# Eight of the last ninety weight blocks loaded as two transfers of unequal partition counts

## The chip, the cores and the metric

The kernel runs on all 8 cores of one Trainium2 chip, each core with its own share of the work and no exchange between them. The time is the device time in microseconds (us) of the slowest core.

## The reference

One decoder block on x of 512 tokens by 2048 channels, float32. Two branches, block-sparse attention (a) and chunkwise retention (b), run beside each other and are merged by gates; then the output projection, and a second gated branch:

```python
h = rms_norm(x, g_mix[i])
proj = h @ w_in[i]
...
y_a = y_a.reshape(B, S, D_A).astype(x.dtype) * jax.nn.silu(z_a)
...
y_b = y_b.reshape(B, S, D_B).astype(x.dtype) * jax.nn.silu(z_b)
merged = jax.nn.sigmoid(g_a) * (y_a @ w_a[i]) + jax.nn.sigmoid(g_b) * (y_b @ w_b[i])
x = x + merged @ w_out[i]
hp = rms_norm(x, g_ple[i])
x = x + jax.nn.sigmoid(hp @ w_ple_gate[i]) * (p[i] @ w_ple_proj[i])
...
return rms_norm(x, g_final)
```

The keys and values of all 512 tokens are needed by every token; the queries, gates and projections only for a core's own tokens.

## The kernel before

**Tiling.** Each core owns 64 of the 512 tokens and reads all the weights itself. The weights, and the parts of x that serve all tokens, come as one stream of 302 blocks. A block is 128 partitions x 1024 float32, so 4 KB for each partition and 512 KB in all. Its number in the stream is `s`, 0 to 301.

**Kinds of blocks.** `keys` (key projections of all tokens), `xT` and `xn` (x itself, transposed or not), `fold` and `val` (keys and values of attention and retention), and `own`: 128 rows of a weight matrix times the core's 64 tokens. The last 96 blocks, 206 to 301, are all `own`: units a0, a1, b0, b1 (the projections `w_a` and `w_b`), out0, out1 (`w_out`), and last gate0, gate1a, gate1b (`w_ple_gate`), of which gate1b's blocks 298 to 301 come at the very end. For an `own` block TensorE does two products of 64 x 512 (gate1a and gate1b: four of 64 x 256), lines L816 and L817.

**Landing places.** A block lands in one of 37 slots of SBUF, named `raw`. SyncE (SP) issues all loads of the stream in one fixed order, `QUEUE`. `LANDS` says for each block its slot and what must have been done with the slot's former content; SP waits for that on a semaphore (`step_done`, which TensorE counts up after each step, or `ctx_done` and others), and then issues the load at L743. Each slot has one semaphore, `raw_landed`, which a load raises by 16 when it has landed; whoever reads a block calls `raw_wait` first. Nothing but SP's order and these waits paces the stream. The stream's loads share SP's queue with a few small ones (`load` entries), of which `g_sb` (2 partitions) is the only one in the last ninety blocks.

**The end.** After the last block TensorE closes the sums of gate1b, ScalarE takes the tanh (L1173), VectorE adds and squares (L1391, L1394, L1398), TensorE sums over partitions (L1086), the root follows (L1269, L1509), then the scaling (L1274, L1512) and two stores of the output from SP and ScalarE (L771, L1276).

The table `UNEVEN` of the change names blocks by `s`. Block 212 is a0's seventh, 224 the third of b0, 236 the seventh of b1, 248 the third of out1, 260 the fifteenth of out0, 272 the third of gate0, 282 gate1b's first and 290 gate0's thirteenth. Behind 290 eleven more blocks follow.

Of the kernel before, what the change touches and what calls it, by code (L numbers as in the profile page):

```python
# [7 lines left out]
P = 128  # L8
# [312 lines left out]
STREAM = [e for e in PLAN if e[0] in BLOCKS]  # L321
# [89 lines left out]
            ((order[:i], s) for order in [[e[1] for e in QUEUE if e[0] in BLOCKS]] for i, s in enumerate(order))}  # L411


def own_positions(core):

    tile, i = np.arange(OWN) // PER, np.arange(OWN) % PER
    return P * (TT - 1 - tile) + PER * core + PER - 1 - i
# [32 lines left out]
def hybrid_block(nc, w_stream, x_t, x_n, x_tok, p_own, cols, g_final, rel_bias, c_onehot, c_mask, c_turn, c_turn_own,  # L450
# [128 lines left out]
    with ExitStack() as ctx:  # L579
# [7 lines left out]
        def sem(name):  # L587
            return ctx.enter_context(nc.semaphore(name))

        raw_landed = {slot: sem(f"raw_landed{slot}") for slot in sorted({slot for slot, _ in LANDS.values()})}  # L590
        gains_landed, row_landed, own_turned = sem("gains_landed"), sem("row_landed"), sem("own_turned")
        eyes_made, bias_in_landed, turn_landed = sem("eyes_made"), sem("bias_in_landed"), sem("turn_landed")
        gap_made, table_landed, rows_landed = sem("gap_made"), sem("table_landed"), sem("rows_landed")
# [50 lines left out]
        def raw_of(s):  # L644
            return raw[LANDS[s][0]][:, :]

        def landing(s):
            return raw_landed[LANDS[s][0]], 16 * LANDINGS[s]

        def raw_wait(eng, s):  # L650
            semaphore, value = landing(s)
            eng.wait_ge(semaphore, value)

        def acc_of(unit):
            return bank[ACC[UNITS[unit][0]]]
# [50 lines left out]
        def _(sp):  # L706
            def slot_empty(former):
                if former is None:
                    return
                kind, i = former  # L710
                if kind == "step":
                    sp.wait_ge(step_done, i + 1)
                elif kind == "scores_a":
                    sp.wait_ge(scores_a_done, i + 1)
                elif kind == "ctx":
                    sp.wait_ge(ctx_done, 2 * (i + 1))
                elif kind == "x_rms":
                    sp.wait_ge(x_mean_done, 1)
                elif kind == "unit_turn":
                    sp.wait_ge(unit_turned, i)  # L720
                elif kind == "k_sum":
                    sp.wait_ge(k_rotated, i)
                elif kind == "queries":
                    sp.wait_ge(scores_b_done, PAIRS)
                    sp.wait_ge(step_done, W_OF["fold", KT - 1] + 1)
                else:
                    sp.wait_ge(lo_ready, SPLIT_OF[kind, i] + 1)
                    if kind == "xT":
                        sp.wait_ge(x_squared, i + 1)

            for e in QUEUE:
                kind = e[0]
                if kind in BLOCKS:
                    s = e[1]
                    slot_empty(LANDS[s][1])
                    if kind == "xT":
                        src = x_t[e[2]]
                    elif kind == "xn":
                        src = x_n[e[2] - TURNED]
                    else:  # L740
                        src = w_stream[W_OF[(kind,) + e[2:]]]
                    semaphore, _ = landing(s)
                    sp.dma_start(raw_of(s), src).then_inc(semaphore, 16)  # L743
                elif kind == "load":
                    what = e[1]
                    if what == "gains":
                        sp.dma_start(cols_sb[:, :], cols).then_inc(gains_landed, 16)
                    elif what == "halves":
                        sp.dma_start(halves_sb[:, :], c_halves).then_inc(halves_landed, 16)
                    elif what == "x_tok":  # L750
                        sp.dma_start(x_row[:, :, :], x_tok).then_inc(row_landed, 16)
                    elif what == "bias":
                        sp.dma_start(rel_sb[:, :], rel_bias).then_inc(bias_in_landed, 16)
                        sp.dma_start(onehot[:, :], c_onehot).then_inc(bias_in_landed, 16)
                        sp.dma_start(mask_row[:, :], c_mask).then_inc(bias_in_landed, 16)
                        sp.dma_start(p_sb[:, :, :], p_own).then_inc(p_landed, 16)
                    elif what == "turn":
                        sp.dma_start(turn_sb[0:P // 2, 0, :], c_turn[0]).then_inc(turn_landed, 16)
                        sp.dma_start(turn_sb[P // 2:P, 1, :], c_turn[1]).then_inc(turn_landed, 16)
                        sp.dma_start(turn_own[:, :, :], c_turn_own).then_inc(turn_landed, 16)  # L760
                    elif what == "bias_table":
                        sp.wait_ge(bias_stored, 16)
                        for head in range(NH):
                            sp.dma_start(table[head * PER:(head + 1) * PER, :],
                                         bass.AP(bias_row, head * REV, [[1, PER], [1, S]])).then_inc(table_landed, 16)
                    elif what == "g_rows":

                        sp.wait_ge(p_a_turned, TT)
                        sp.dma_start(g_sb[:, :, :].rearrange("p u c -> p (u c)"), g_final).then_inc(rows_landed, 16)
# [34 lines left out]
        def _(pe):  # L804
# [18 lines left out]
            def own_step(s, u, k):  # L823
# [18 lines left out]
                if operand == "x1" and k in (0, steps // 2):  # L842
                    pe.wait_ge(x1_f_ready, 1 if k == 0 else 2)
                raw_wait(pe, s)
                st = {"h": h, "p": p_sb, "y_a": y_a, "y_b": y_b, "m": m_f, "x1": x1_f}[operand]
                if name in ("gate1a", "gate1b"):
# [23 lines left out]
            def fold_step(s, ft):  # L870
                acc = fold_banks[ft % 2]
                if ft == 0:
                    pe.wait_ge(q_a_ready, 1)

                    pe.wait_ge(*emptied["z_a"])
                elif ft == 1:

                    pe.wait_ge(q_rotated, 1)
                else:
                    pe.wait_ge(qk_lo_ready, ft - 1)  # L880
                raw_wait(pe, s)
                part = raw_of(s).rearrange("p (h w f) -> p h w f", h=NH, w=2)
                for head in range(NH):
                    for w in range(2):
                        mm = pe.matmul(acc[w * OWN:(w + 1) * OWN, head * OWN:(head + 1) * OWN], part[:, head, w, :],  # L885
                                       q_a[:, head, :], start=head == 0, stop=head == NH - 1)
                mm.then_inc(step_done, 1)
# [723 lines left out]
```

## Time and profile before

| | |
|---|---|
| median of 3 runs | 504.08 us (503.6 to 523.44) |
| the profiled execution's own time | 504.49 us |
| its span, first to last instruction | 502.8 us (slowest core; 500.1 to 502.8 over the eight) |
| TensorE busy | 466.3 us, 93% |
| VectorE, ScalarE busy | 119.8 us, 122.4 us |
| bytes read from HBM by the core | 159.63 MB, 319 GB/s over the span |

The profile covers one core, the slowest; the eight differ by 2.7 us. "DMA" in its rows is the mean busy share of the core's 16 DMA engines, and "GB/s" what they moved together. The granted TensorE clock is given as a share of 2.4 GHz. A busy TensorE is no proof that it is the bound, since a matmul's record includes time in the pipeline.

### The profile page before, as it was taken

Reading aid. Unit: us, or ns where it says so; the run is one execution under the profiler, and the core shown is the slowest. Engines: PE = TensorE matmul, PEld = TensorE weight load, DVE = VectorE, ACT = ScalarE, POOL = GpSimd, SP = SyncE. Lnnn points to the kernel's source line nnn. Section 1 sums busy time; section 2 is a strip of 40 time slices with the busy share of each in tenths; the row PEclk is TensorE's granted clock in tenths of the full one; section 3 lists DMA queues with packets and bytes.
Section 4 is the critical chain, followed back from the end, with each engine's and each line's share of the span. In section 5 each row is a group of like instructions: output and inputs, shape, how many; then the busy total and the mean of one; then the engine's idle time right before and its main releaser. Section 6 shows DMA issues by size and latency. Waiting matters only on the chain.

```text
span 502.8 us, 7222 instructions; the slowest of 8 cores (500.1 to 502.8 us)
## 1 busy us (share of the span) xinstructions
PE 466.3 (93%) x3066; PEld 280.5 (56%) x3066; DVE 119.8 (24%) x197; ACT 122.4 (24%) x211; POOL 18.8 (4%) x19
## 2 busy tenths in 40 slices
PE   0999999999999997999999989999998999998764
PEld 0856573663556555676666638888886333333322
DVE  2636504902201044322122450000101011020012
ACT  4535517212201051212122042222224000011013
POOL 5000000260000000000000000000000000000000
PEclk9999999999999999999999999999999999999997
DMA  8999999999999999999999999999999999999991
GB/s 233 329 328 329 317 343 322 325 336 337 326 311 344 340 307 340 338 332 315 318 338 337 328 317 341 342 306 335 336 341 307 342 340 321 330 319 344 323 307 59
DMA packets 44935, 160.64 MB, mean 320 GB/s; under 512 B 5300, under 2 KB 5558, under 8 KB 44904
## 3 DMA queue, kind: packets, MB, share of 16 engines
q1 hardware_dynamic: 44744, 159.91, 97.0%
q8 instruction: 24, 0.39, 0.3%
q10 hardware_dynamic: 160, 0.28, 0.1%
q14 instruction: 7, 0.06, 0.1%
HBM read 159.63 MB, written 0.54 MB: 319 GB/s over the span
## 4 chain that ended last, share of the span: by engine, by line
PE 77%; DMA 13%; DVE 5%; ACT 3%; issue 2%; SPq 0%; DVEq 0%; ACTq 0%
PE bank L816 28%; PE bank L806 12%; DMA raw<-in_w_stream 12%; PE bank L807 11%; PE bank L808 11%; PE bank L939 6%; PE bank L885 3%; PE bank L973 2%; ACT k_swap L1206 2%; DMA cols_sb<-in_cols 1%; DVE k_rot L1419 1%; DVE k_swap L1416 1%; PE bank L946 1%; PE bank L1010 1%; DVE slot L1305 1%
## 5 line engine op out<-in xcount | busy, mean ns | idle before, releaser
L816 PE MATMUL bank<-raw,h 128*64 128x512 f32 x256 | 117.2, 597 | 0.8 <-ACT t_gb L1160 0.8
L817 PE MATMUL bank<-raw,h 128*64 128x512 f32 x256 | 117.2, 597 | 0.0
L816 PEld LDWEIGHTS bank<-raw,h 128*64 128x64 f32 x256 | 32.2, 137 | 59.7 <-issue 58.0
L806 PE MATMUL bank<-xT_hi,slot 128*128 128x512 f32 x128 | 53.0, 414 | 12.6 <-DVE slot L1305 12.6
L807 PE MATMUL bank<-xT_lo,slot 128*128 128x512 f32 x128 | 50.9, 398 | 0.0
L808 PE MATMUL bank<-xT_hi,slot 128*128 128x512 f32 x128 | 50.6, 395 | 0.0
L816 PE MATMUL bank<-raw,x_f 128*64 128x256 f32 (+1 forms) x96 | 34.4, 483 | 10.3 <-DMA raw<-in_w_stream 10.2
L806 PEld LDWEIGHTS bank<-xT_hi,slot 128*128 128x128 f32 x128 | 24.5, 192 | 28.3 <-issue 23.4
L806 PE MATMUL bank<-weights,xn_hi 128*128 128x512 f32 x96 | 34.9, 363 | 1.0 <-issue 1.0
L817 PE MATMUL bank<-raw,x_f 128*64 128x256 f32 (+1 forms) x96 | 34.5, 484 | 0.0
L807 PE MATMUL bank<-weights,xn_hi 128*128 128x512 f32 x96 | 34.2, 356 | 0.0
L808 PE MATMUL bank<-weights,xn_lo 128*128 128x512 f32 x96 | 34.0, 354 | 0.0
L817 PEld LDWEIGHTS bank<-raw,h 128*64 128x64 f32 x256 | 32.2, 137 | 0.0
L939 PE MATMUL bank<-raw,ctx_sb 128*64 128x128 f32 x512 | 29.7, 274 | 0.0
L816 PEld LDWEIGHTS bank<-raw,x_f 128*64 128x64 f32 x96 | 11.8, 143 | 31.4 <-DMA raw<-in_w_stream 20.7
L939 PEld LDWEIGHTS bank<-raw,ctx_sb 128*64 128x64 f32 x512 | 27.8, 137 | 1.1
L816 PE MATMUL bank<-raw,m_f 128*64 128x512 f32 x64 | 28.1, 594 | 0.0
L817 PE MATMUL bank<-raw,m_f 128*64 128x512 f32 x64 | 28.1, 594 | 0.0
L808 PEld LDWEIGHTS bank<-xT_hi,slot 128*128 128x128 f32 x128 | 24.6, 192 | 5.5
L807 PEld LDWEIGHTS bank<-xT_lo,slot 128*128 128x128 f32 x128 | 24.6, 192 | 4.9 <-issue 0.2
L1243 ACT ACTIVATE ctx_sb<-bank 128x512 f32<-128x512 f32 x24 | 14.4, 599 | 46.8 <-PE bank L808 46.8
L1305 DVE TENSOR_TENSOR slot<-raw,slot 128x1024 fp32r<-128x1024 f32 x16 | 20.7, 1301 | 20.7 <-ACT slot L1113 20.6
(171 smaller groups left out, 597.1 us busy)
## 6 DMA issues: line engine op xcount, KB each, us to landing
raw<-in_w_stream SPq DMA_DIRECT2D x292, 512.0 KB, 17.0
raw<-in_x_t SPq DMA_DIRECT2D x8, 512.0 KB, 11.9
raw<-in_x_n SPq DMA_DIRECT2D x2, 512.0 KB, 19.6
x_row<-in_x_tok SPq DMA_DIRECT2D x1, 512.0 KB, 7.4
turn_sb<-in_c_turn SPq DMA_DIRECT2D x2, 128.0 KB, 16.1
table<-bias_row SPq DMA_DIRECT2D x8, 32.0 KB, 12.9
out<-ple SPq DMA_DIRECT2D x1, 256.0 KB, 2.6
out<-ple ACTq DMA_DIRECT2D x1, 256.0 KB, 2.7
```

What stands on the lines that cost most here:

```text
L806: pe.matmul(acc, st_hi, mv_hi, start=first, stop=False)
L807: pe.matmul(acc, st_hi, mv_lo, start=False, stop=False)
L808: return pe.matmul(acc, st_lo, mv_hi, start=False, stop=last)
L816: pe.matmul(acc[0:OWN, :], st, left, start=first, stop=last)
L817: return pe.matmul(acc[OWN:P, :], st, right, start=first, stop=last)
L885: mm = pe.matmul(acc[w * OWN:(w + 1) * OWN, head * OWN:(head + 1) * OWN], part[:, head, w, :], q_a[:, head, :], start=head == 0, stop=head ...
L939: mm = pe.matmul(acc[w * OWN:(w + 1) * OWN, i * P:(i + 1) * P], part[:, head * OWN:(head + 1) * OWN], raw_of(s)[:, head * DH:(head + 1) * ...
L946: mm = pe.transpose(to[:, j * P:(j + 1) * P], row[:, j * P:(j + 1) * P], ident)
L973: mm = pe.transpose(bank[X_BANKS[i % 2]][:, t * P:(t + 1) * P], x[:, t * P:(t + 1) * P], ident)
L1206: act.activation(k_swap[to:to + 64, j, :], key_banks[j][at:at + 64, :], COPY).then_inc(k_swapped, 1)
L1243: act.activation(ctx_sb[:, n % CTX_RING, :, :].rearrange("p w (h b t) -> p (w h) b t", h=NH, b=TT) [:, :, 2 * half:2 * half + 2, :], acc[: ...
L1305: dve.tensor_tensor(lo, raw_of(s), hi.bitcast(F32), ALU.subtract).then_inc(lo_ready, 1)
```

## The change

Eight `own` blocks get an entry in the table `UNEVEN`, which gives a number of partitions n. SP loads such a block with two instructions: partitions 0 to n - 1 as the first transfer on the slot's `raw_landed` semaphore, and partitions n to 127 as a second on a new semaphore `rest_landed` of the block's own. `raw_wait` waits for both. The other blocks, the order of the stream, the slots and all arithmetic stay. Each block's bytes stay 512 KB.

```diff
+UNEVEN = {212: 120, 224: 126, 236: 117, 248: 121, 260: 108, 272: 120, 282: 117, 290: 121}
...
+        rest_landed = {s: sem(f"rest_landed{s}") for s in sorted(UNEVEN)}
...
         def raw_wait(eng, s):
             semaphore, value = landing(s)
             eng.wait_ge(semaphore, value)
+            if s in UNEVEN:
+                eng.wait_ge(rest_landed[s], 16)
...
                     semaphore, _ = landing(s)
-                    sp.dma_start(raw_of(s), src).then_inc(semaphore, 16)
+                    if s in UNEVEN:
+                        n = UNEVEN[s]
+                        sp.dma_start(raw_of(s)[0:n, :], src[0:n, :]).then_inc(semaphore, 16)
+                        sp.dma_start(raw_of(s)[n:P, :], src[n:P, :]).then_inc(rest_landed[s], 16)
+                    else:
+                        sp.dma_start(raw_of(s), src).then_inc(semaphore, 16)
```

SP's queue of loads around block 290, near the end of the program, before the change. `raw36` is the slot in which block 290 lands, and the size is partitions x elements:

```order
L743 DMA raw33_150<-in_w_stream 128x1024 [waits step_done]
L743 DMA raw34_152<-in_w_stream 128x1024 [waits step_done]
L743 DMA raw20_98<-in_w_stream 128x1024 [waits step_done]
L743 DMA raw36_156<-in_w_stream 128x1024 [waits step_done]
L743 DMA raw4_66<-in_w_stream 128x1024 [waits step_done]
L743 DMA raw12_82<-in_w_stream 128x1024 [waits step_done]
```

The same place of the changed kernel:

```order
L756 DMA raw33_150<-in_w_stream 128x1024 [waits step_done]
L756 DMA raw34_152<-in_w_stream 128x1024 [waits step_done]
L756 DMA raw20_98<-in_w_stream 128x1024 [waits step_done]
L753 DMA raw36_156<-in_w_stream 121x1024 [waits step_done]
L754 DMA raw36_156<-in_w_stream 7x1024
L756 DMA raw4_66<-in_w_stream 128x1024 [waits step_done]
```

One load of 128 partitions has become one of 121 and one of 7, which follow each other in the same queue; the second waits for nothing of its own. The same happens at seven other places, so SP issues 326 rows for 318.

TensorE at the same block, before:

```order
L816 MATMUL bank0<-raw20_98,x1_f_174 64x512 [waits raw_landed20]
L817 MATMUL bank0<-raw20_98,x1_f_174 64x512
L816 MATMUL bank0<-raw36_156,x1_f_174 64x512 [waits raw_landed36]
L817 MATMUL bank0<-raw36_156,x1_f_174 64x512
L816 MATMUL bank0<-raw4_66,x1_f_174 64x512 [waits raw_landed4]
```

And after:

```order
L829 MATMUL bank0<-raw20_98,x1_f_174 64x512 [waits raw_landed20]
L830 MATMUL bank0<-raw20_98,x1_f_174 64x512
L829 MATMUL bank0<-raw36_156,x1_f_174 64x512 [waits rest_landed290,raw_landed36]
L830 MATMUL bank0<-raw36_156,x1_f_174 64x512
L829 MATMUL bank0<-raw4_66,x1_f_174 64x512 [waits raw_landed4]
```

TensorE's order is the same; its first product of the block waits for two semaphores.

## Rows read from the trace of the kernel before

**Rows 1.** The page, the span in 40 slices: granted clock, DMA share in tenths, GB/s.

```profile
PE   0999999999999997999999989999998999998764
...
PEclk9999999999999999999999999999999999999997
DMA  8999999999999999999999999999999999999991
GB/s 233 329 328 329 317 343 322 325 336 337 326 311 344 340 307 340 338 332 315 318 338 337 328 317 341 342 306 335 336 341 307 342 340 321 330 319 344 323 307 59
```

**Rows 2.** DMA issues by tile: op, count, KB each, median us from issue to landing.

```profile
raw<-in_w_stream SPq DMA_DIRECT2D x292, 512.0 KB, 17.0
raw<-in_x_t SPq DMA_DIRECT2D x8, 512.0 KB, 11.9
raw<-in_x_n SPq DMA_DIRECT2D x2, 512.0 KB, 19.6
...
turn_sb<-in_c_turn SPq DMA_DIRECT2D x2, 128.0 KB, 16.1
table<-bias_row SPq DMA_DIRECT2D x8, 32.0 KB, 12.9
```

**Rows 3.** Chain that ended last, from 435 us: start, length, what.

```profile
435.44 0.16 PE bank L816
435.60 21.38 DMA raw<-in_w_stream
456.98 0.04 issue
457.02 0.53 PE bank L816
457.55 37.19 DMA raw<-in_w_stream x2
494.75 0.04 issue
494.79 0.43 PE bank L816
...
498.95 0.72 ACT ple L1274
```

**Rows 4.** TensorE in order of time: start, length, operation, idle before it and releaser.

```profile
485.93 0.43 PE L816 MATMUL bank<-raw,x_f 128*64 128x256 f32 x1 [0.66 <-DMA raw<-in_w_stream]
...
487.85 0.43 PE L816 MATMUL bank<-raw,x_f 128*64 128x256 f32 x1 [0.83 <-DMA raw<-in_w_stream]
```

**Rows 5.** Windows of the slowest core: stretch, busy engines, granted clock, DMA share, GB/s.

```profile
300.00:350.00 50.00, 50.00 (x438) 43.67 (x438) 0.00 (x0) 11.42 (x20) 0.00 (x0) 1.00 1.01 331
350.00:400.00 50.00, 48.15 (x416) 36.42 (x416) 5.42 (x7) 14.15 (x27) 0.00 (x0) 0.97 1.01 332
400.00:450.00 50.00, 50.00 (x237) 16.84 (x234) 5.52 (x8) 2.64 (x6) 0.00 (x0) 1.00 1.00 328
...
488.00:490.00 2.00, 1.34 (x12) 0.67 (x12) 0.00 (x0) 0.00 (x0) 0.00 (x0) 1.00 0.75 279
490.00:492.00 2.00, 1.56 (x16) 0.72 (x12) 0.73 (x2) 0.47 (x1) 0.00 (x0) 1.00 0.23 94
492.00:494.00 2.00, 1.74 (x14) 0.83 (x14) 0.54 (x2) 0.51 (x2) 0.00 (x0) 1.00 0.06 27
```

**Rows 6.** The loads of L743 issued from 440 to 475 us, by source line.

```profile
L743 SPq DMA_DIRECT2D raw<-in_w_stream x24: 429/1302/3959, 439.2 to 474.2; - x24
...
DMA to landing us min/median/max: 17.0/19.2/20.6
```

**Rows 7.** SP's waits from 350 to 390 us: for whom, total us, times, longest.

```profile
SPq L743 <- PE bank L808: 25.9, 4, 6.8
SPq L743 <- PE bank L939: 5.5, 13, 0.5
```

**Rows 8.** Windows of the slowest core, the first 20 us.

```profile
0.00:20.00 20.00, 8.38 (x30) 6.75 (x31) 6.42 (x8) 12.06 (x16) 6.90 (x11) 1.00 0.90 264
```

More of the change, by code:

```diff
@@ L411 @@
             ((order[:i], s) for order in [[e[1] for e in QUEUE if e[0] in BLOCKS]] for i, s in enumerate(order))}
+UNEVEN = {212: 120, 224: 126, 236: 117, 248: 121, 260: 108, 272: 120, 282: 117, 290: 121}
+assert all(e[0] not in ("keys", "xT", "xn") for e in STREAM if e[1] in UNEVEN)
 def own_positions(core):
```

## The prediction

> **What bounds the kernel now.** I read the page's 40 slices first, then the chain that ended last, then TensorE in order of time near the end, and last the windows. In the slices [rows 1] two rows look full: TensorE and DMA. To see which one sets the end, the chain helps [rows 3]: from 435.6 to 494.75 us it consists of DMA, 21.38 and 37.19 us, with one TensorE product between them. After that come the last products and a tail of small operations. TensorE itself says the same [rows 4]: for the late blocks it waits 0.66 or 0.83 us for the load each time. Up to about 435 us TensorE still works off blocks that had landed ahead; then it has caught up and runs at the pace of the loads. The windows [rows 5] show that the DMA engines are busy all the time from 300 to 450 us (share 1.00 to 1.01) at 328 to 332 GB/s. So the stream of loads is one unbroken job, and whatever is added to it anywhere in the last ninety blocks arrives at the end.
>
> Two details of the windows matter more here than usual. First, what 4 KB (a row of a block, one partition's part) costs on one of 16 engines: at 400 to 450 us 1.00 x 16 x 4.096 KB / 328 GB/s = 0.200 us. When few engines are left, it is less: from 490 to 492 us 0.23 x 16 x 4.096 / 94 = 0.160 us, from 492 to 494 us 0.06 x 16 x 4.096 / 27 = 0.146 us. So with all 16 busy the engines hold each other up through something that they share, and an engine that falls idle makes the others faster. Second, the 16 do not end together: from 492 to 494 us the share is 0.06, which is one engine of 16, and from 490 to 492 us 3.7 of them [rows 5]. One lagging engine sets the last landing, some 2 us behind most others. The last load was issued at 474.2 us [rows 6], 20 us before it landed, so nothing in issuing sets the end either.
>
> **The change part by part.** *Eight more loads on SP.* One takes SP 0.429 us at least and 1.302 us in the median [rows 6], but SP issues ahead: from issue to landing a load takes 17.0 to 20.6 us, ten blocks or more at 512 KB / 328 GB/s = 1.6 us each. Eight times 1.3 us is 10 us of SP over 140 us, in which it also sits in waits for TensorE (25.9 us of the 40 from 350 to 390 us [rows 7]). Cost 0; without that cover it would be 0.43 us each, 3.4 us.
>
> *Eight more waits on TensorE.* The profile shows no row for a wait that is already met. Each stands in front of a product that waits for its block anyway (0.66 and 0.83 us [rows 4]) or, before 435 us, has its block long landed. Behind it in TensorE's queue are the block's two products and all later blocks; who waits for them is SP, for a slot. Cost 0 if the small transfer lands with the large one. It was issued right behind and adds at most 2 rows to an engine, 0.4 us, before the next block, which needs 1.6 us, is there.
>
> *The bytes.* They are the same, 512 KB per block, at the same 4 KB per partition.
>
> *How the rows lie on the engines.* This is the real term. 128 rows are 8 on each of 16 engines. For n rows the trace has no example: its transfers of the stream have 128 partitions, and `turn_sb` (64) and `table` (16) are powers of two as well [rows 2]. I bound it by ways of dividing. (a) As even as possible on 16: the heaviest engine gets 8 + 1 rows per block, 8 rows more in all. (b) In equal shares, on as many engines as divide n: 120 = 15 x 8, 126 = 14 x 9, 117 = 13 x 9, 121 = 11 x 11, 108 = 12 x 9, and the rests 8 x 1, 2 x 1, 11 x 1, 7 x 1 and 10 x 2. If always the same first engines are taken, the first two get 9, 10, 10, 12, 11, 9, 10, 12 = 83 rows for 64, so 19 more; the next five 18, then 16, 14, 14 and 12 more, and the last five 12, 21, 39, 48 and 64 fewer. (c) In equal shares on a power of two of engines: 640 rows on the first. The Trainium skill (DMA: Bandwidth & Descriptors, "Why a DMA increments its semaphore by 16 and not by 1") states (b): the largest number of engines up to 16 that divides the partition count, the lowest-numbered ones. No transfer of this trace can show it; by it the term would be the 19 rows.
>
> I take (b): what the rows show, all 16 engines busy under loads of 128, is a division in equal shares, and (b) is the one that keeps shares equal with the fewest idle engines. I price it from both sides. Upper side: the heaviest engines are also the lagging one's kind and pay every row in full, 19 x 0.200 = 3.8 us. Lower side: the total is the same, all engines slow each other equally, and only the uneven end costs. In rows: the light engines are done after 656, 672, 681, 699 and 708 of the rows of ninety blocks, the heaviest after 739, against 720 for all. At 0.200 us with 16 busy and in proportion with fewer, but never under 0.160 us, that is 131.2 + 3.0 + 1.6 + 2.9 + 1.4 + 5.0 = 145.1 us for 144.0 us: 1.1 us. Between them the lagging engine decides. If it is one of the eleven loaded ones, its extra rows come at 0.146 us or more, 2.8 us, less what the others' idling gives it back. I take 2.0 us. Is there a gain below nothing? Only if the lagging engine is a light one (below).
>
> **Sum.** 504.5 us (profiled execution's own time) + 0 + 0 + 2.0 = 506.5 us. The median of the runs shown lies 0.4 us under the profiled execution, so I predict 506.1 us. A measurement of this kernel can tell about 2%, 10 us, from no change; this forecast is no change.
>
> **Rivals.** *R1, the lagging engine is one of the five relieved.* Then it loses 12 to 64 rows, 1.9 us or more at 0.160, and no longer sets the end. The next ones end about 492.3 us instead of 494.75 us [rows 3, 5] and get up to 19 rows x 0.160 = 3.0 us: +0.5 us, 504.6 us; with fewer rows on the new last one down to -1 us, 503 us. For it: one engine is clearly behind the rest at the end [rows 5], so who it is matters. Against: eleven of the sixteen are loaded. The Trainium skill (DMA: Bandwidth & Descriptors, "Latency and other measured facts") says that engines 7 and 15 are usually slower. The rows here show one slow engine without its number; were it 15, the rule would make R1 true, were it 7, the forecast.
>
> *R2, division (a), or the late rows are absorbed.* Division (a) costs up to 8 rows, 0.5 to 1.6 us. And the first three uneven blocks are loaded where SP waits for TensorE 25.9 us of 40 us [rows 7], so that later landings there could be hidden. Against that the DMA share is 1.01 there [rows 5], and what is busy without pause hides nothing. 504.5 to 505.5 us.
>
> *R3, slower: the odd counts fall on few engines.* Division (c), or a count like 117 or 121 on a single engine. By (c) the first engine gets 640 rows for 64: 576 x 0.146 to 0.160 = 84 to 92 us, since then it works alone; some 590 us. It decides from 10 us up, so from 63 rows at 0.160 us: a single block of 121 rows on one engine (113 more rows, 18 us, not coverable by the lagging engine's 0 us of slack) is enough. For it: every transfer seen so far has a power of two of partitions. Against: nothing in the rows ties the engines to powers of two.
>
> *R4, the uneven transfers also move slower.* Partitions then meet other engines than usual. The nearest row for a slower rate is the first 20 us [rows 8]: 0.90 x 16 x 4.096 / 264 = 0.223 us per row, 0.023 us more than late. On 83 rows that is 1.9 us on top of 3.8 us: 510.2 us with everything at its worst.
>
> **How the numbers follow.** Forecast, 505.3 to 508.5 us: 0.50. R1: 0.22. R2: 0.13. R4, between 508.5 and 511 us: 0.08. R3: 0.07. From these: slower by over 2% 0.07, faster by over 2% 0.01 (no case gives it; kept for what I do not see), same 0.92. The range leaves out R3, the upper half of R4 and R1's lower edge: 503.6 to 509.5 us.
>
> **What would show it.** In the changed kernel the chain should still end with DMA up to the last landing, at about 496.8 us, with the 8 us tail unchanged. The DMA share should fall under 1 in the windows from 350 us on, by up to 184 rows of 11520 (1.6%), as light engines run empty. Just before the last landing there should be a stretch with about eleven engines busy (share near 0.7) where it now falls steeply. The loads of 120 and 8, 126 and 2 and so on should show landing times within about 2 us of their neighbours'. SP's issues should stay ahead of the landings by 15 us or more. R3 would show as a share near 0.1 for tens of us and a GB/s to match; R1 as a last landing at or before 495 us with no single engine left behind. If the span grows with the DMA share still at 1.00, the price per row has risen, and R4 is right. What would make the forecast wrong altogether is a division of rows that none of (a) to (c) describes.

## The result and the profile after

The changed kernel takes 513.38 us, median of 4 runs (512.22 to 513.98), beside 504.41 us before (4 runs). The ratio is 1.0187, with a 95% interval from 1.0173 to 1.0202: 9 us slower. The interval reaches just over the 2% line. The forecast was 506.1 us with a range up to 509.5 us, so the time lies outside it, above. One run of before, at 523.44 us, was disturbed (a lower clock on some cores), and the ratios here leave such runs out.

The profiled execution of the changed kernel took 513.7 us, with a span of 511.9 us on its slowest core, core 7. Two of the rows of the 40 slices that answer to [rows 1]:

```profile
DMA  8999999999999999999999999999999999999971
GB/s 225 328 331 319 330 340 331 316 332 336 320 321 340 345 310 338 333 323 325 333 343 311 335 332 333 323 332 294 300 333 283 334 335 286 334 309 304 300 292 61
```

The DMA engines are as busy as before, and yet from slice 28 on (345 us and later) the GB/s fall to 283, 286, 294, 300 and 292 in single slices, where they were 307 to 344. Time is lost while every engine works. A finer cut of the stretch with the first two uneven blocks shows it best. The columns are those of [rows 5]: stretch, busy engines, granted clock, DMA share, GB/s.

```profile
342.00:346.00 4.00, 4.00 (x36) 3.40 (x33) 0.00 (x0) 0.10 (x1) 0.00 (x0) 1.00 1.03 333
346.00:350.00 4.00, 4.00 (x23) 3.42 (x22) 0.00 (x0) 1.70 (x3) 0.00 (x0) 1.00 1.03 237
350.00:354.00 4.00, 4.00 (x68) 3.69 (x67) 1.23 (x1) 1.54 (x2) 0.00 (x0) 1.00 1.04 250
354.00:358.00 4.00, 4.00 (x21) 3.40 (x22) 0.00 (x0) 0.93 (x2) 0.00 (x0) 1.00 1.02 389
366.00:370.00 4.00, 4.00 (x22) 3.42 (x21) 0.00 (x0) 1.38 (x2) 0.00 (x0) 1.00 1.01 239
370.00:374.00 4.00, 4.00 (x52) 3.66 (x52) 0.00 (x0) 1.38 (x2) 0.00 (x0) 1.00 1.04 253
374.00:378.00 4.00, 4.00 (x41) 3.45 (x38) 0.00 (x0) 0.00 (x0) 0.00 (x0) 1.00 1.02 372
```

Two blocks pass here, 212 (120 + 8) and 224 (126 + 2). Around each there is a dip of some 8 us, 237 to 253 GB/s at a share of 1.01 to 1.04, with 372 to 389 GB/s for 4 us behind it. The kernel before has 306 to 357 GB/s from 346 to 378 us on its slowest core, core 1:

```profile
346.00:350.00 4.00, 4.00 (x24) 3.37 (x24) 0.00 (x0) 1.35 (x4) 0.00 (x0) 1.00 1.00 339
350.00:354.00 4.00, 4.00 (x66) 3.78 (x65) 1.23 (x1) 1.50 (x2) 0.00 (x0) 1.00 1.03 357
```

The other cores say the same: from 346 to 350 us the eight have 299 to 353 GB/s before (mean 330) and 223 to 277 GB/s after (mean 246).

By the share, a row of 4 KB takes 1.03 x 16 x 4.096 / 237 = 0.285 us in the dip and 1.02 x 16 x 4.096 / 389 = 0.172 us behind it, for 0.200 us in the steady stream. All 16 engines are slow at once, also with the rows of whole blocks, since the block itself is only 1.6 us of the stream. The dip and its repayment together leave 346 to 358 us at (237 + 250 + 389) / 3 = 292 GB/s; against 332 that is 0.48 MB or 1.4 us for one block.

The end, beside [rows 5]:

```profile
492.00:496.00 4.00, 4.00 (x15) 1.36 (x13) 0.00 (x0) 0.00 (x0) 0.00 (x0) 0.66 0.78 314
496.00:500.00 4.00, 3.68 (x32) 2.01 (x30) 2.08 (x3) 1.41 (x3) 0.00 (x0) 1.00 0.34 140
500.00:504.00 4.00, 3.49 (x28) 1.54 (x24) 1.27 (x3) 0.98 (x3) 0.00 (x0) 1.00 0.12 49
```

The last landing is at 504.28 us where it was 494.75 us. The engines fall idle over 12 us, from 492 us on, not over 6. Were their work shared out evenly, 0.78 x 4 + 0.34 x 4 + 0.12 x 4 = 5.0 us of it would be left at 492 us, and the end would be 497.0 us; it comes 7.3 us later. Before, from 488 us, it was (0.75 + 0.23 + 0.06) x 2 = 2.1 us of work and an end 4.7 us later than even. So on this core the longer uneven end takes 2.6 us of the 9.5 us, and what is left, 7 us, goes to the dips. This is a subtraction, and rough: eight times the 1.4 us of the first dip would be 11 us. That the unequal row counts make this end, as I had forecast, is not shown by it: even64 below, with equal counts, has as long a one.

The uneven loads land no later after their issue than their neighbours do (op, count, KB each, median us to landing; 480 KB is 120 partitions). These rows stand beside [rows 2]:

```profile
raw<-in_w_stream SPq DMA_DIRECT2D x284, 512.0 KB, 17.9
...
raw<-in_w_stream SPq DMA_DIRECT2D x2, 480.0 KB, 17.8
```

The chain that ended last is still one of loads (start, length, what), as in [rows 3]:

```profile
467.96 19.70 DMA raw<-in_w_stream
...
488.56 15.72 DMA raw<-in_w_stream
504.28 0.04 issue
504.32 0.43 PE bank L829
```

The spans of the eight cores have come apart. Four of them:

```profile
core 0: 498.4 us, clock 0.990
core 1: 507.9 us, clock 0.990
...
core 6: 502.6 us, clock 0.990
core 7: 511.9 us, clock 0.980
```

Before they were 500.1 to 502.8 us, mean 501.7 us; now the mean is 506.2 us and cores that are neighbours differ by up to 9.5 us. The program's time is the slowest core's, so in this execution about half of the 9 us is a later mean and half is spread. Core 0, whose dip at 346 to 350 us is over after 4 us, has even ended before its old time here; in the three other executions it took 500.2 to 511.3 us.

```profile
346.00:350.00 4.00, 4.00 (x22) 3.40 (x21) 0.00 (x0) 1.20 (x2) 0.00 (x0) 1.00 1.01 223
350.00:354.00 4.00, 4.00 (x47) 3.62 (x47) 0.14 (x1) 2.14 (x3) 0.00 (x0) 1.00 1.04 376
```

### The profile page after: what moved, and what is told of

Its sections match the earlier page's. It is cut to its first block, busy times and chain, and to the rows that moved or that the text cites. A ratio compares the mean times of both kernels' runs of the same rounds, so it can differ in the third digit from the quotient of the medians.

```text
span 511.9 us, 7237 instructions; the slowest of 8 cores (498.4 to 511.9 us)
## 1 busy us (share of the span) xinstructions
PE 472.2 (92%) x3066; PEld 280.8 (55%) x3066; DVE 119.2 (23%) x197; ACT 122.4 (24%) x211; POOL 18.7 (4%) x19
## 2 busy tenths in 40 slices
DMA packets 44975, 160.64 MB, mean 314 GB/s; under 512 B 5340, under 2 KB 5598, under 8 KB 44944
## 4 chain that ended last, share of the span: by engine, by line
PE 73%; DMA 16%; DVE 5%; ACT 3%; issue 2%; SPq 0%; DVEq 0%; ACTq 0%
PE bank L829 26%; DMA raw<-in_w_stream 15%; PE bank L819 12%; PE bank L820 11%; PE bank L821 11%; PE bank L952 6%; PE bank L898 3%; PE bank L986 2%; ACT k_swap L1219 2%; DMA cols_sb<-in_cols 1%; DVE k_rot L1432 1%; DVE k_swap L1429 1%; PE bank L959 1%; PE bank L1023 1%; DVE slot L1318 1%
## 5 line engine op out<-in xcount | busy, mean ns | idle before, releaser
L829 PE MATMUL bank<-raw,x_f 128*64 128x256 f32 (+1 forms) x96 | 37.2, 518 | 10.2 <-DMA raw<-in_w_stream 10.1
L830 PE MATMUL bank<-raw,x_f 128*64 128x256 f32 (+1 forms) x96 | 37.3, 520 | 0.0
L829 PE MATMUL bank<-raw,m_f 128*64 128x512 f32 x64 | 31.0, 625 | 3.2 <-DMA raw<-in_w_stream 3.1
L830 PE MATMUL bank<-raw,m_f 128*64 128x512 f32 x64 | 31.0, 626 | 0.0
```

The costliest lines, as they stand in the source:

```text
L829: pe.matmul(acc[0:OWN, :], st, left, start=first, stop=last)
L830: return pe.matmul(acc[OWN:P, :], st, right, start=first, stop=last)
```

## The experiments

My theory after seeing this: the uneven blocks are moved at a worse rate (T1; it is R4 of the forecast, at a higher price). Its rival: it is the unequal number of rows on the engines that costs (T2; the forecast's own mechanism, priced too low there), so that equal shares cost nothing. A third: two DMAs and two waits per block cost by themselves, however they are cut (T3). Unless an edit says otherwise, it replaces the two `dma_start` lines of the changed kernel (src is the block in memory, n the table's number, P is 128) and applies to the same eight blocks. Times are ratio x 504.4 us. The kernel before took about 504 us on the chips of the first runs and 508.8 us on the chip of the last four (half_dst, half_src, odd63, turn128), so spans and times of those four compare only with that.

### Equal shares, and counts of one kind

```diff
-UNEVEN = {212: 120, 224: 126, 236: 117, 248: 121, 260: 108, 272: 120, 282: 117, 290: 121}
+UNEVEN = {s: 112 for the same eight blocks}   # 112 + 16: 7 + 1 rows on each of 16 engines
```

> The same eight blocks come as two transfers, but of 112 and 16 partitions, which every engine can share equally (7 and 1 rows each), so the split, the eight extra issues, the eight extra waits and a first transfer of fewer than 128 partitions stay, and only the unequal load goes. Theory A (the unequal load of the 16 DMA engines costs the 9 us): no measurable difference from before, 503.5 to 505.5 us, all eight cores within 3 us of each other, and 326 to 332 GB/s in every window up to 480 us. Theory B (splitting a block, or the second semaphore, costs it): 510 to 514 us, as the changed kernel.

Ratio 1.0129 [1.0085, 1.0173], +6.5 us. The dips are there, although no engine has a row more than another:

```profile
346.00:350.00 4.00, 4.00 (x23) 3.42 (x22) 0.00 (x0) 1.67 (x3) 0.00 (x0) 1.00 1.01 257
350.00:354.00 4.00, 4.00 (x68) 3.70 (x67) 1.23 (x1) 1.54 (x2) 0.00 (x0) 1.00 1.01 283
354.00:358.00 4.00, 4.00 (x21) 3.40 (x22) 0.00 (x0) 0.96 (x2) 0.00 (x0) 1.00 1.03 397
```

From 346 to 350 us the eight cores have 244 to 266 GB/s, as low as in the changed kernel. So T2 is not the main cause. The same with 120 everywhere (15 engines with 8 rows, 8 more with one each) and with 121 (11 engines with 11 rows):

> All eight blocks as 120 and 8 partitions. In shares by the largest number of engines that divides the count, this puts 8 more rows on engines 0 to 7, leaves 8 to 14 as they were and takes 64 rows from engine 15. Theory A1 (the cost goes with the rows added to the heaviest engine, 19 in the changed kernel for 9 us): 9 x 8/19 = 3.8 us more than before, 508 us. Theory A2 (it goes with the rows that the light engines are short of, 184 in the changed kernel): 9 x 64/184 = 3.1 us, 507.5 us. Theory C (one count among the five, such as 121, makes it all): under 1 us, 504 to 505.5 us.

> All eight blocks as 121 and 7 partitions: eleven engines of eleven rows and seven of one, so 32 more rows on engines 0 to 6, 24 more on 7 to 10 and 64 fewer on 11 to 15. Theory A1 (heaviest engine's rows): 9 x 32/19 = 15 us more than before, 519 us. A2 (missing rows of the light engines, 320 for 184): 9 x 320/184 = 15.7 us, 520 us. If each extra row of the heaviest engine only costs what a row costs with all engines busy, 0.2 us: 6.4 us, 511 us. Theory B (the split as such): 513 us again.

They gave 1.0172 [1.0112, 1.0233] and 1.0203 [1.017, 1.0237]. The order is that of the load on the heaviest engine, 8 rows more at 120 and 32 more at 121 than at 112 (the intervals of 112 and 120 overlap, so that step is not clear of noise), but the step from 112 to 121 is 3.7 us and the step from the kernel before to 112 is 6.5 us. Most of the price is there before any inequality.

### Where the blocks stand

```diff
-UNEVEN = {212: 120, 224: 126, 236: 117, ...}
+UNEVEN = {102: 120, 114: 126, 126: 117, 138: 121, 150: 108, 162: 120, 172: 117, 180: 121}
```

> The same eight counts in the same order, but on blocks about 110 places earlier in the stream (102, 114, 126, 138, 150, 162, 172, 180), loaded from about 165 to 300 us, with some 120 blocks of 128 partitions behind them. Theory A (the rows are paid once): 9 us more again, 513 us, and the windows after 350 us back at 328 to 332 GB/s. Theory D (unequal loads set the engines apart, and engines that stand at different blocks get less out of the memory until the end): the windows from 350 to 480 us stay at 310 to 320 GB/s and the time is 515 to 522 us. Theory E (the engines fall in step again where the loads wait for free slots): 504 to 508 us.

Ratio 1.0156 [1.0122, 1.019]. The dips went with the blocks (sum of the eight cores' GB/s 2571 from 150 to 200 us, where the kernel before has 2659, and 2632 from 400 to 450 us, where before and after have 2634 and 2556). A loss at 170 us reaches the end as one at 350 us does: the stream has no slack to hide it in, as the forecast had it.

```profile
170.00:178.00 8.00, 8.00 (x37) 4.59 (x34) 0.00 (x0) 0.00 (x0) 0.00 (x0) 1.00 1.02 268
178.00:182.00 4.00, 4.00 (x21) 1.78 (x21) 2.49 (x4) 1.71 (x3) 0.00 (x0) 1.00 1.02 392
```

### Two transfers without a cut in the partitions

```diff
-sp.dma_start(raw_of(s)[0:n, :], src[0:n, :]).then_inc(semaphore, 16)
-sp.dma_start(raw_of(s)[n:P, :], src[n:P, :]).then_inc(rest_landed[s], 16)
+sp.dma_start(raw_of(s)[:, 0:n], src[:, 0:n]).then_inc(semaphore, 16)         # n = 896
+sp.dma_start(raw_of(s)[:, n:STEP], src[:, n:STEP]).then_inc(rest_landed[s], 16)
```

> The same eight blocks come as two transfers again, but cut by columns: all 128 partitions with 896 columns, and all 128 with 128 columns. Issues, waits and semaphores are those of the split into 112 and 16 partitions; each engine still writes the same partitions as with a whole block. Theory P (a transfer of another partition count gives the partitions to other engines than usual, and these slow down all others while it is under way): no dips to 260 to 290 GB/s behind the eight loads, 503.5 to 505.5 us. Theory Q (a second transfer, its issue and its completions cost 0.8 us a time, whatever its shape): 510 to 512 us, with the dips. Short rows of 512 bytes could add 0.1 us a block under either.

Ratio 1.0024 [1.0013, 1.0034], +1.2 us, and no dip (324 to 353 GB/s from 346 to 374 us). Two issues, two semaphores and two waits per block are 1.2 us at most; T3 is out as the main cause.

### One transfer from another place in memory

```diff
+flat = w_stream.rearrange("w p c -> (w p) c")
+sp.dma_start(raw_of(s), flat[w * P - n:w * P - n + P, :]).then_inc(semaphore, 16)   # shifted: n = 9
+sp.dma_start(raw_of(s), flat[w * P:(w + 2) * P:2, :]).then_inc(semaphore, 16)       # strided, the other kernel
```

> One transfer of 128 partitions per block again, one semaphore, but the eight blocks are read from a place 9 rows (36 KB) before their own in the memory of the weights, so their contents are wrong, and so is the output. Theory H (the dips come from the memory side: rows of one block read by engines in another phase than usual): dips behind the eight loads, 508 us or more. Theory P (they come from which engine writes which partitions): none, 503.5 to 505.5 us.

> One transfer of 128 partitions per block, as before, but the eight blocks take every second row out of 256 rows of the weights' memory, so each engine reads at other distances and the contents of these blocks are wrong. Theory P (the dips come from which engine writes which partitions of SBUF): no dips, 503.5 to 505.5 us. Theory H2 (they come from which rows of memory an engine reads one after the other): dips to 290 GB/s or less behind the eight loads, 508 us or more.

Shifted by 9 rows: 1.0005 [0.9976, 1.0034], with no dip. Every second row of memory: 1.0048 [1.0019, 1.0077], +2.4 us and at most 3.9 us, for reading from twice the span. This one is not free of dips: core 7, at a granted clock of 0.998, has 264 GB/s from 346 to 350 us, and core 5, at 0.994, has 237 GB/s from 366 to 370 us, where no core of the kernel before is under 299. So the reading side can slow the stream too, but the rows that an engine reads are not what costs 9 us.

### Halves that are neighbours, and halves that alternate

```diff
+raw_of(s)[0:64, :],  src[0:64, :]     and  raw_of(s)[64:P, :],  src[64:P, :]      # even64
+raw_of(s)[0:P:2, :], src[0:P:2, :]    and  raw_of(s)[1:P:2, :], src[1:P:2, :]     # parity64
```

> The eight blocks as two halves of 64 partitions, four rows to each engine and half. Theory P: dips to 260 to 290 GB/s behind each of the eight, 508 to 513 us, since a half gives an engine four neighbouring partitions and not the ones of a whole block. Theory S (only the small second transfer of 16 or fewer neighbouring partitions hurts, all engines writing into one corner): no dips or slight ones, 504 to 506 us.

> Two halves of 64 partitions again, but the even partitions first and then the odd ones. If an engine takes a sixteenth of a transfer's partitions in order, it writes four partitions spread over eight; over the whole block each group of four partitions gets as much traffic as in a whole block, but two engines at a time from outside. Theory P1 (any transfer in which engines leave the partitions that they write in a whole block slows all): dips as with the halves, 510 to 513 us. Theory P2 (only several engines on the same few neighbouring partitions at one time hurt): much less than the halves cost, 504 to 508 us.

This pair decides most. Both cut a block into 64 and 64 partitions with equal shares for 16 engines, at the same 4 KB per row. The neighbouring halves gave 1.0163 [1.0144, 1.0182], 8.2 us slower, with dips:

```profile
346.00:350.00 4.00, 4.00 (x22) 3.41 (x21) 0.00 (x0) 1.57 (x3) 0.00 (x0) 1.00 1.03 247
350.00:354.00 4.00, 4.00 (x68) 3.80 (x67) 1.23 (x1) 1.77 (x3) 0.00 (x0) 1.00 1.01 255
354.00:358.00 4.00, 4.00 (x25) 3.29 (x21) 0.00 (x0) 0.67 (x2) 0.00 (x0) 1.00 1.02 390
```

The alternating ones gave 1.0001 [0.9987, 1.0015] and none; from 346 to 378 us no window of any core is under 279 GB/s, and the kernel before itself goes down to 278:

```profile
346.00:350.00 4.00, 4.00 (x45) 3.58 (x46) 0.03 (x1) 2.14 (x3) 0.00 (x0) 1.00 1.01 346
350.00:354.00 4.00, 4.00 (x45) 3.49 (x42) 1.20 (x1) 0.00 (x0) 0.00 (x0) 1.00 0.98 321
354.00:358.00 4.00, 4.00 (x23) 3.46 (x23) 0.00 (x0) 1.20 (x2) 0.00 (x0) 1.00 1.02 349
```

So the second transfer and its wait, cut this way, cost nothing measurable; the columns' 1.2 us may belong to their shorter rows, which no run tests. What costs is which partitions, or rows, stand together in one transfer. To see whether it is the partitions written or the rows read, the two ends were crossed:

```diff
+raw_of(s)[0:64, :],  src[0:P:2, :]    and  raw_of(s)[64:P, :],  src[1:P:2, :]     # half_dst
+raw_of(s)[0:P:2, :], src[0:64, :]     and  raw_of(s)[1:P:2, :], src[64:P, :]      # half_src
```

> Halves of 64 partitions on the eight blocks: written to the lower 64 partitions and then the upper 64, as in the costly halves, but read from the even and then the odd rows of the block in memory, as in the free ones (so the rows of these blocks are in a wrong order, and the output is wrong). Theory SBUF (the cost comes from where is written): dips to 240 to 290 GB/s and about 8 us, 512 us. Theory memory (it comes from which rows are read): no dips, 503.5 to 505.5 us.

> The mirror of it: read from the lower 64 rows and then the upper 64 rows of each block, as in the costly halves, but written to the even and then the odd partitions, as in the free ones (wrong order again, wrong output). Theory SBUF: no dips, 503.5 to 505.5 us. Theory memory: dips and about 8 us, 512 us.

In both, the rows of the eight blocks land in a wrong order, so the output is wrong while sizes and counts stay. Neighbouring halves written: 1.019 [1.0158, 1.0221]. Neighbouring halves read: 1.0000 [0.9988, 1.0012]. Half_dst first, half_src behind it:

```profile
346.00:350.00 4.00, 4.00 (x24) 3.46 (x23) 0.00 (x0) 1.24 (x3) 0.00 (x0) 1.00 1.00 280
350.00:354.00 4.00, 4.00 (x64) 3.78 (x64) 1.22 (x1) 2.11 (x3) 0.00 (x0) 1.00 1.02 249
```

```profile
346.00:350.00 4.00, 4.00 (x23) 3.38 (x22) 0.00 (x0) 1.20 (x2) 0.00 (x0) 1.00 1.00 345
350.00:354.00 4.00, 4.00 (x53) 3.70 (x53) 0.54 (x1) 2.14 (x3) 0.00 (x0) 1.00 1.02 328
```

It is the side that is written, the partitions of SBUF. The Trainium skill (SBUF — State Buffer, "Door 1: The DMA port swizzle (why `[64,N]` ≈ `[32,N]`)") says that a transfer enters SBUF by 16 ports, 8 partitions each, and that partitions 0 to 63 reach only 8 of them and 64 to 127 the other 8; by its map even partitions reach all 16. These four runs agree in sign and place. An estimate from its 436 GB/s for all ports: 512 KB through half of them is 2.4 us in place of 1.6 us, 0.8 us per block, 6.4 us for eight; even64 took 8.2 us. The ports are a reading, though, and not shown: the trace doesn't say which engine wrote which partition, and by the same map 112 neighbouring partitions reach all 16 ports, while even112 costs 6.5 us.

Even64 also settles what the long end of the changed kernel is worth as a sign. Its engines have equal row counts, and its slowest core, core 0, ends like this:

```profile
492.00:496.00 4.00, 3.49 (x22) 1.25 (x20) 1.27 (x2) 0.69 (x1) 0.00 (x0) 1.00 0.52 210
496.00:500.00 4.00, 3.41 (x28) 1.54 (x24) 1.29 (x4) 1.20 (x3) 0.00 (x0) 1.00 0.21 86
500.00:504.00 4.00, 3.60 (x30) 1.61 (x26) 0.78 (x2) 0.55 (x3) 0.00 (x0) 1.00 0.04 15
```

The work left at 492 us is (0.52 + 0.21 + 0.04) x 4 = 3.1 us, and the last landing, at 502.8 us, comes 7.7 us later than an even end would. That is 3.0 us more than before the change, with no engine given a row too many.

### Small extra transfers beside a whole block

```diff
+sp.dma_start(raw_of(s), src).then_inc(semaphore, 16)
+sp.dma_start(scratch[16 * i:16 * i + 16, :], src[16 * i:16 * i + 16, 0:CH]).then_inc(rest_landed[s], 16)  # extra16
+sp.dma_start(scratch[i:P:8, :], src[i:P:8, 0:CH]).then_inc(rest_landed[s], 16)                            # extra16s
```

> The eight blocks come whole, in one transfer of 128 partitions; behind each comes one more load, of 16 neighbouring partitions with 2 KB each, into a place that nothing uses (32 KB, 0.1 us of traffic). It is one row per engine, so 16 engines write into 16 partitions. Theory P with the small part as the culprit: dips behind the eight, 507 to 510 us. If the large part (112, 120, 64 partitions) makes the dips and a small one only its own rows: at most 0.2 us each, 504 to 506.5 us.

> As the one with an additional load of 16 neighbouring partitions, but of 16 partitions that stand 8 apart, so that each engine's one row goes to another part of SBUF. Theory P2 (crowding on neighbouring partitions): less than with the neighbouring ones, 504 to 505 us. Theory P1 (any engine outside its usual partitions): the same as with the neighbouring ones.

With 16 partitions that are neighbours the two comparable runs took 504.97 and 505.30 us, for a median of 503.6 us of the kernel before on the same chip: 1.4 to 1.7 us more, too few for a ratio. With 16 that are 8 apart: 1.0028 [1.0012, 1.0043], +1.4 us. Of this the 0.26 MB more that they move are some 0.8 us (an estimate at 330 GB/s). Neither has a dip: from 346 to 378 us no window of any core is under 287 GB/s. A small transfer of 2 KB rows beside a whole block does not make the dip. This speaks for the first transfer of each pair (108 to 126 partitions) as the costly one, but a rest of 4 KB rows by itself wasn't tried.

### Eight blocks in a row

```diff
+UNEVEN = {s: 112 for s in range(244, 252)}
```

> Eight splits into 112 and 16 partitions again, but of eight blocks in a row (244 to 251) in place of eight that stand 8 to 12 blocks apart. The engines pass one block at different times, some 7 us from the first to the last, so a lone split disturbs for about 7 us, and eight in a row for 8 x 1.6 + 7 = 20 us instead of 8 x 7 = 56 us. Theory P with that: a third of the cost of the scattered ones, 2 to 3 us more than before, 506.5 us, and one long dip. Theory Q (a fixed price per transfer): 6.5 us more, 511 us. Theory R (the price is per row of the split blocks, however they lie): the same 6.5 us.

Ratio 1.0105 [1.0089, 1.0121], +5.3 us. I had expected a third of even112's cost if dips overlap. They do, into one of 24 us, and the price stays near that of eight single ones:

```profile
396.00:400.00 4.00, 4.00 (x20) 1.29 (x18) 0.69 (x1) 0.00 (x0) 0.00 (x0) 1.00 1.03 254
400.00:404.00 4.00, 4.00 (x22) 1.34 (x20) 0.69 (x1) 0.00 (x0) 0.00 (x0) 1.00 1.05 219
...
416.00:420.00 4.00, 4.00 (x22) 1.34 (x18) 1.38 (x2) 0.35 (x1) 0.00 (x0) 1.00 1.02 232
420.00:424.00 4.00, 4.00 (x22) 1.41 (x20) 0.00 (x0) 0.24 (x1) 0.00 (x0) 1.00 1.01 309
424.00:428.00 4.00, 4.00 (x22) 1.32 (x20) 0.00 (x0) 0.00 (x0) 0.00 (x0) 1.00 1.04 407
```

The cost goes by the blocks, some 0.7 us each here and 0.8 us in even112, and not by the number of dips.

### Unequal shares without the deep dips

```diff
+raw_of(s)[0:P:2, :],     src[0:P:2, :]      -> semaphore        # 64: 4 rows on each of 16
+raw_of(s)[1:P - 1:2, :], src[1:P - 1:2, :]  -> rest_landed[s]   # 63: 7 rows on each of 9
+raw_of(s)[P - 1:P, :],   src[P - 1:P, :]    -> rest_landed[s]   # 1 row on one
-                eng.wait_ge(rest_landed[s], 16)
+                eng.wait_ge(rest_landed[s], 32)
```

> Each of the eight blocks comes as the even partitions (64), the odd ones but the last (63) and partition 127 alone. In equal shares by the largest divisor up to 16 that is 4 rows on each of 16 engines, 7 on each of the first 9, and 1 on the first: 12 rows on the first engine, 11 on the next eight and 4 on the last seven, so the first has 32 rows more than with whole blocks, as with 121 and 7 partitions, but nothing is written to neighbouring partitions only. Theory U (unequal loads cost 0.15 to 0.2 us per extra row of the heaviest engine): 4.8 to 6.4 us, 509 to 511 us. Theory V (they are made up for by the memory, all engines being slowed by it alike): under 2 us, 504 to 506 us. Windows: no dips below 290 GB/s under either.

By division (b) the first engine gets 12 rows per block, eight others 11, seven 4: 32 rows more on the heaviest over eight blocks. Ratio 1.0055 [1.0041, 1.007], +2.8 us. All121 has the same 32 rows more on its heaviest engine, but writes neighbouring partitions, and took 1.0203, +10.2 us. The two are 7.4 us apart, so most of all121's price hangs on which partitions stand together, and not on the counts. In odd63 the slowest core has 293 to 350 GB/s from 346 to 378 us, and the end has a long fall too:

```profile
488.00:492.00 4.00, 2.65 (x12) 0.40 (x8) 0.00 (x0) 0.00 (x0) 0.00 (x0) 1.00 0.91 309
492.00:496.00 4.00, 3.46 (x26) 1.54 (x24) 2.07 (x3) 1.41 (x3) 0.00 (x0) 1.00 0.45 183
496.00:500.00 4.00, 3.29 (x28) 1.57 (x26) 1.27 (x3) 0.98 (x3) 0.00 (x0) 1.00 0.25 103
```

That is 0.09 us per row on the heaviest engine, less than half of the 0.200 us that I had as the upper price, and it may be less still: the means of the eight cores show shallow dips (313 and 301 GB/s from 346 to 354 us, 314 and 297 from 366 to 374 us, for 330, 322, 325 and 337 before), which the 2.8 us contain. For the 19 rows of the change it makes 1.7 us (an estimate). With even112's 6.5 us the sum is 8.2 us for 9.0 us measured, and even112's interval is 2.2 us to either side.

### A pair of halves that the kernel before already has

The kernel before loads `turn_sb` as two transfers of 64 neighbouring partitions. Its trace at 28 to 36 us shows what they do, a dip like the others:

```profile
28.00:30.00 2.00, 2.00 (x9) 1.66 (x10) 2.00 (x4) 1.47 (x2) 0.00 (x0) 1.00 0.97 237
30.00:32.00 2.00, 2.00 (x10) 1.66 (x9) 1.02 (x1) 0.00 (x0) 0.00 (x0) 1.00 1.05 300
32.00:36.00 4.00, 4.00 (x20) 1.64 (x20) 0.80 (x2) 0.00 (x0) 0.00 (x0) 1.00 1.02 377
```

```diff
-sp.dma_start(turn_sb[0:P // 2, 0, :], c_turn[0]).then_inc(turn_landed, 16)
-sp.dma_start(turn_sb[P // 2:P, 1, :], c_turn[1]).then_inc(turn_landed, 16)
+sp.dma_start(turn_sb[:, 0, :], c_turn).then_inc(turn_landed, 16)
+act.activation(turn_sb[P // 2:P, 1, :], turn_sb[P // 2:P, 0, :], COPY).then_inc(sin_moved, 1)
```

(made from the kernel before, with its waits and the layout of `c_turn` to match)

> The kernel before with its own two transfers of 64 neighbouring partitions (the cosines and sines, loaded at 14 us) made into one of 128 partitions, and one more small copy on ScalarE to bring the sines to their place; the result is the same. In the trace of the kernel before, the memory rate falls to 237 GB/s at 28 to 30 us, when these pass. Theory SBUF: no such dip, and 0.3 to 1 us less than before. If that dip has another cause, it stays and the time is the same within 0.3 us.

The dip went:

```profile
28.00:30.00 2.00, 2.00 (x10) 0.75 (x7) 1.46 (x5) 2.00 (x3) 0.00 (x0) 1.00 1.00 320
30.00:32.00 2.00, 2.00 (x10) 1.63 (x10) 2.00 (x4) 1.12 (x2) 0.00 (x0) 1.00 1.00 329
32.00:36.00 4.00, 4.00 (x19) 2.54 (x17) 0.66 (x1) 0.00 (x0) 0.00 (x0) 1.00 0.99 294
```

The time didn't: 1.0021 [1.001, 1.0031], 1.1 us slower where I had expected 0.3 to 1 us faster. The kernel before repays its dip at once with 377 GB/s at 32 to 36 us, where this one has 294. Whether the extra copy on ScalarE or that lower rate takes the gain wasn't told apart. The version as a whole is not faster. No experiment points to a version that beats the kernel before; parity64 and half_src equal it.

## Why the prediction was wrong

- **The stream of loads sets the end, and a loss anywhere in it arrives.** Right. The chain ends with loads at 504.28 us, and early shows the same for blocks loaded some 180 us sooner.
- **Eight more issues on SP, eight more waits on TensorE: cost 0.** Right, by parity64, which has both at 1.0001.
- **Division (b), 19 rows more on the heaviest engine.** The shares were right: the semaphore records of a 120-partition load show 15 engines' landings, those of 126, 117, 121 and 108 show 14, 13, 11 and 12. The Trainium skill (DMA: Bandwidth & Descriptors, "Why a DMA increments its semaphore by 16 and not by 1") has this rule, and the trace agrees also in sum: each engine of a transfer writes one small record for the semaphore, and the page's count of packets under 512 B rises from 5300 to 5340, as 168 such records for 128 make it. The price was taken at 2.0 us. Odd63 gives at most 1.7 us for it. The end of core 7 can't confirm it, since even64 has as uneven an end with equal counts.
- **R4, "the uneven transfers also move slower", with 0.08 and 1.9 us.** Here the forecast failed. Its sum had no term for the rate at all: "The bytes" were called the same and put at nothing, and a slower rate was left to this rival. The mechanism was named there, also that partitions then meet other engines than usual, but its price came from [rows 8], the first 20 us at 264 GB/s, as 0.023 us more on each of 83 rows. In the changed kernel's core 7 it is 0.07 to 0.09 us more on every row of all 16 engines for about 8 us around each block, paid back in part. In time that is 6.5 us for eight blocks in even112, 8.2 us in even64. Two things were wrong in that step. I charged the slow rate only to the uneven block's own rows, while whole blocks on either side pay too. And I took a row from the start of the program, when the trace of before had two 64-partition loads of `turn_sb`, listed in [rows 2], with 237 GB/s at 28 to 30 us while they pass. I read their count and size there, to argue on the division, but never the rate around them.
- **R1, the lagging engine is relieved.** Not shown. Core 0's span fell from 502.5 to 498.4 us in one execution, but in another it was 511.3 us, and its shorter dip is as good a reason. The slowest core decides, so it brings nothing. The row of the Trainium skill that the forecast quotes for R1, on engines 7 and 15, gives this as specific to transfers whose descriptors software writes; these loads run on the queue that the page of the profile calls hardware_dynamic, so it bore on them less than the forecast let it. **R2** (absorbed) and **R3** (few engines) didn't happen.
- **What would show it.** The sign that I had given for R4, a longer span with the DMA share still at 1.00, is what came: 1.02 at 315 GB/s from 400 to 450 us, for 1.00 at 328 [rows 5]. The fall of the share that I expected from 350 us on did not come; as I read it, light engines don't run empty there, since further loads are already queued for them. The stretch with about 0.7 of the engines busy came, at 492 to 496 us (0.78).

```profile
400.00:450.00 50.00, 47.03 (x218) 14.88 (x213) 4.83 (x7) 1.92 (x4) 0.00 (x0) 1.00 1.02 315
```

The range failed for a further reason: the slowest core decides. Eight cores that ended within 2.7 us of each other end within 13.5 us, which the forecast had at nothing.

## What to carry to other kernels

In a stream of loads that sets the end, as here, keep every transfer on all 128 partitions; if a block must be cut, cut it so that each part is spread over all partitions (every second one), or by columns, and never at a partition number, even one that divides evenly. A full DMA share doesn't say that the stream runs at its rate: read the GB/s beside it, in windows of a few us. And before a transfer of a new shape is priced, look for the nearest one of that shape in the trace and read the rate around it, not only its own duration.

## What the runs showed of the hardware that I had not expected

- One 512 KB block cut between neighbouring partitions slows all 16 engines for 4 to 8 us, from 0.200 us per 4 KB row to 0.27 to 0.29 us (core 7 of the changed kernel). Cut into alternating partitions it does nothing that can be measured.
- After a dip a core gets 370 to 407 GB/s for 4 us, though the steady stream has 326 to 333 with all engines busy. On core 2 of half_dst it doesn't come within that time (294 GB/s from 354 to 358 us). What allows it, and why the steady stream doesn't reach it, stays open.
- Why 112 + 16 costs nearly as much as 64 + 64 stays open: 112 neighbouring partitions cover most of SBUF. Either rows of one transfer crowd on a few places, or engines, given 7 rows for 8, meet each other where they usually don't; no run separates the two.
- Neighbouring cores come apart by up to 12.6 us (even64, cores 0 and 1: 510.4 and 497.8 us), in another order from run to run. With odd63, which has only shallow dips, the eight ended within 1.6 us in the profiled execution and within 3.6 to 5.4 us in the others.
